# Rate-times-key products of scans 1 to 5 issued from GpSimd instead of VectorE

## The chip, the cores and the metric

The kernel runs on one core of one Trainium2 chip. The metric is the device time of one execution in microseconds (us), lower is better. A core has five engines that run their own instruction streams and wait for each other by semaphores: TensorE (PE, with weight loads shown as PEld), VectorE (DVE), ScalarE (ACT), GpSimd (POOL) and SyncE (SP).

## The reference, cut to what matters

One sampler step of a two-layer backbone: 128 context tokens and 256 latent tokens go through attention, a gated MLP, a bidirectional RWKV-7 mixer and a mixture of experts. The change touches the RWKV-7 mixer alone:

```python
def wkv_scan(s0, r, w, k, v, kk, a, reverse):
    def step(s, inp):
        r_t, w_t, k_t, v_t, kk_t, a_t = inp
        sa = jnp.einsum('bhij,bhj->bhi', s, -kk_t)
        s = s * w_t[:, :, None, :] + sa[..., None] * (kk_t * a_t)[:, :, None, :] + v_t[..., None] * k_t[:, :, None, :]
        return s, jnp.einsum('bhij,bhj->bhi', s, r_t)
...
for d in range(2):
    w_d = jnp.exp(-DECAY_SCALE * jax.nn.sigmoid(P['rwkv_w0'][l, d] + jnp.dot(jnp.tanh(xw[:, :, d]), P['rwkv_w2'][l, d])))
    a_d = jax.nn.sigmoid(P['rwkv_a0'][l, d] + jnp.dot(xa[:, :, d], P['rwkv_a2'][l, d]))
    k_d = heads(kr * (1 + (a_d - 1) * P['rwkv_k_a'][l]))
    s_fin, o_d = wkv_scan(s_init[d], r_h, heads(w_d), k_d, v_h, kk, heads(a_d), reverse=(d == 1))
    bonuses.append(jnp.sum(r_h * k_d * P['rwkv_r_k'][l], axis=-1, keepdims=True) * v_h)
```

`k_d`, the key times a rate made from `a_d`, is what the changed instructions compute. It enters the scan, and its sum over both directions enters the bonus.

## The kernel before, in words

The order of all work is written out by hand, one stream per engine, inside a loop over the two layers. Every instruction goes through a helper (`InOrder`) that makes the engine wait for its own previous instruction too. All matmuls of PE are issued in one helper and so have line L1463; transposes of keys have L1726.

The scan over 384 tokens is done in blocks of 128 tokens. `SCANS = [(0,0),(1,0),(0,1),(1,2),(0,2),(1,1)]` lists six scans of one layer as (direction, block). Each scan n inverts a triangular system in six levels (lv 0 to 5, two halves g each), and it is pipelined by one scan: while scan n is inverted, the inputs of scan n+1 are made. The operands are tiles of 128 partitions x 512 (four groups of 128 tokens): `SG` (decays first, later the rates of the keys), `SA` (rates), `CUM` (decay sums and their exponentials), `K_`, `R_` (convolved keys and queries, parts of `CV`), `KK` (normalised keys), `KS` (sum over directions of `k_d`), `KA` (scaled keys), `AR` and `BE` (queries and updates, two buffers).

What each engine does in scan n, in its order:

- POOL masks a block per level and half (L549, 12 a scan, 128x256). Level 0 waits for ACT's copies of the block grams (`gb_ready`, L757); later levels wait for PE (`y_filled`). After the sixth level POOL has nothing until the next scan's level 0.
- ACT copies PSUM results (L768, L779, L780, L791, L757, L761, L750), makes the decays (L697), rates (L704), exponentials (L711 to L714) and, in level 4, the rates of the keys into `SG` (`key_rates`, L719, four instructions), whose last one sets `exp_ready` to 2n+2.
- DVE subtracts each level's step (`invert`, L1148, L1145 for level 0), masks grams (L1132, L1134), and after level 4 makes the inputs of scan n+1: `scale_removal` L1076, `scale_queries` L1080, `scale_updates` L1084 and L1085. Then come `invert(n, 5, 0)` and `invert(n, 5, 1)` (L1148 twice), then `rate_keys` L1089, `scale_keys` (L1094 add, or L1096 copy where the block is seen for the first time, then L1099). Its next instruction is `cross_blocks` L1110, which waits for PE.
- PE runs `level_y` and `level_x` of the levels, `turn_keys` (L1726), `residue(n)` and then `block_grams(n+1)`, which waits for `queries_ready` (L1085) and for all `invert` of scan n.

The product L1089 waits for `exp_ready`, L1099 waits for `tm_filled` (the previous `KA` has been turned) and sets `keys_ready`. Who waits for `keys_ready`: `pair_grams(n+1, 0)` on PE in level 2 of the next scan, and ACT's `decays(n+2)` (L697), which writes `SG` again in level 1 of the next scan.

Of the kernel before, what the change touches and what calls it, by code (L numbers as in the profile page):

```python
# [21 lines left out]
ALU = mybir.AluOpType  # L22
# [3 lines left out]
P = 128  # L26
# [81 lines left out]
CV_AT = [0, 129, 257]  # L108
# [5 lines left out]
SCANS = [(0, 0), (1, 0), (0, 1), (1, 2), (0, 2), (1, 1)]  # L114


def program(nc, xT, weights, params, rows, consts, yT, new_k, new_v, new_s, depth=DEPTH):
    h2_dram = nc.dram_tensor("h2_rows", (T, D), F32).ap()
    y_dram = nc.dram_tensor("y_rows", (T * TOP_K, D), F32).ap()
    with ExitStack() as ctx:  # L120
# [90 lines left out]
        CV = at(ARENA - 12 * CVW, 12, CVW)  # L211
# [3 lines left out]
        KS = at(B1, QT, CVW); B1 += QT * CVW  # L215
        BES = at(B1, 2, 512); B1 += 1024
        SG = at(B1, QT, P); B1 += 512
        SA = at(B1, QT, P); B1 += 512
        CUM = at(B1, QT, P); B1 += 512
# [3 lines left out]
        KA = at(B1, QT, P); B1 += 512  # L223
# [98 lines left out]
        def lsem(name):  # L322
# [21 lines left out]
        wa_filled, decay_ready, rate_ready, cum_ready, exp_ready = (  # L344
            lsem(n) for n in ("wa_filled", "decay_ready", "rate_ready", "cum_ready", "exp_ready"))
        keys_ready = lsem("keys_ready")
        tm_filled, tm_ready = lsem("tm_filled"), lsem("tm_ready")
# [68 lines left out]
        def arrive(eng):  # L416

            eng.drain().then_inc(arrived, 1)
# [108 lines left out]
        @block.gpsimd  # L527
        def _(eng):
            do0 = InOrder(eng, pool_ready)
            for i, v in enumerate((EPS, 1e-12, GN_EPS, 0.0)):  # L530
                do0(eng.memset(epscol[:, i:i + 1], v))
            do0(eng.memset(csil[:, 2 * KD:2 * KD + 30], 0.0))

            eng.wait_ge(const_landed, 32)
            with eng.Fori(0, depth) as layer:
                do = InOrder(eng, pool_step)

                eng.wait_ge(h_ready, KD)
                for col in (0, 1 + CTX, 2 + T):
                    do(eng.memset(RAW[:, :, col:col + 1], 0.0), raw_zeroed)  # L540
                for n, (d, c) in enumerate(SCANS):
                    for lv in range(LEVELS):
                        for g in range(2):
                            if lv == 0:
                                eng.wait_ge(gb_ready, 4 * n + 2)
                            if n or lv:
                                eng.wait_ge(y_filled, 2 * LEVELS * n + 2 * lv + g - 1)
                            m = CON["level"] + (d * LEVELS + lv) * HALF_P
                            do(eng.tensor_tensor(BL[:, g, :].rearrange("p (u t) -> p u t", u=4), GB[:, 4 * g:4 * g + 4, :],  # L549
                                                 con[:, None, m:m + HALF_P].to_broadcast([P, 4, HALF_P]), ALU.mult), block_ready)  # L550

                for t in range(NT):
                    eng.wait_ge(sg_ready, 2 * t + 2)
                    if t:
                        eng.wait_ge(sht_filled, t)
                    do(eng.tensor_tensor(sh_hid, sh_gated, sh_upped, ALU.mult), sh_hid_ready)
                    if t == 0:
                        do(eng.memset(ROWS_IN[0], 0.0), blank)
                        do(eng.memset(more_w[0], 0.0), blank)

                def gather(i):
                    c = SEQ[i]
                    if i >= X_RING:
                        eng.wait_ge(xt_filled, i - X_RING + 1)
                    eng.indirect_dma_start(ROWS_IN[i % X_RING], None, h2_dram, bass.IndirectOffsetOnAxis(from_row[:, c:c + 1], 0),  # L565
                                           bounds_check=T - 1, oob_is_err=False).then_inc(xg_landed[i % X_RING], 16)

                eng.wait_ge(list_ready, 1)
                eng.wait_ge(h2_written, 16 * NT)
                for i in range(X_RING):  # L570
                    if i:
                        do(eng.memset(ROWS_IN[i], 0.0), blank)
                    gather(i)
                eng.wait_ge(sg_ready, 2 * NT)
                do(eng.memset(more_w[2], 0.0), blank)
                gather(X_RING)
                eng.wait_ge(list_ready, 2)

                def send(i):
                    c = SEQ[i]  # L580
                    eng.wait_ge(yo_act, i + 1)
                    eng.wait_ge(yo_dve, i + 1)
                    eng.indirect_dma_start(y_dram, bass.IndirectOffsetOnAxis(to_row[:, c:c + 1], 0), YO[:, i % 2, :], None,  # L583
                                           bounds_check=T * TOP_K - 1, oob_is_err=False).then_inc(y_sent[i % 2], 16)

                for i in range(PAIRS):
                    if i + X_RING + 1 < PAIRS:
                        gather(i + X_RING + 1)
                    if i:
                        send(i - 1)  # L590
                send(PAIRS - 1)
                arrive(eng)
                depart(eng, "pool", layer)
# [313 lines left out]
        def _(eng):  # L907
# [4 lines left out]
            with eng.Fori(0, depth) as layer:  # L912
                do = InOrder(eng, dve_step)
# [94 lines left out]
                R_, K_, V_ = CV[:, 0:4, :], CV[:, 4:8, :], CV[:, 8:12, :]  # L1008
                W1 = CVW - 1
                for u in range(24 + 9):  # L1010
# [10 lines left out]
                    if u < 24:  # L1021
                        n = P if u % NT == 0 else T
# [4 lines left out]
                    if 1 <= u <= 24:  # L1027
                        w = u - 1
                        n = P if w % NT == 0 else T
# [38 lines left out]
                def at_scan(n):  # L1068
                    a = CV_AT[SCANS[n][1]]
                    return slice(a, a + P)  # L1070
# [13 lines left out]
                    do(eng.tensor_tensor(BE, SA, CUM, ALU.mult))  # L1084
                    do(eng.tensor_tensor(BE, BE, KK[:, :, at_scan(n)], ALU.mult), queries_ready)  # L1085

                def rate_keys(n):
                    eng.wait_ge(exp_ready, 2 * n + 2)
                    do(eng.tensor_tensor(SG, SG, K_[:, :, at_scan(n)], ALU.mult))  # L1089

                def scale_keys(n):
                    KSn = KS[:, :, at_scan(n)]
                    if SCANS[n][1] in [x[1] for x in SCANS[:n]]:
                        do(eng.tensor_tensor(KSn, KSn, SG, ALU.add))  # L1094
                    else:
                        do(eng.tensor_copy(KSn, SG))  # L1096
                    if n:
                        eng.wait_ge(tm_filled, n)
                    do(eng.tensor_tensor(KA, SG, CUM, ALU.mult), keys_ready)  # L1099

                def centre_state(n):
# [58 lines left out]
                scale_removal(0)  # L1160
                scale_queries(0)
                scale_updates(0)
                rate_keys(0)
                scale_keys(0)
                eng.wait_ge(modb_filled, MOD_B + 1)
                do(eng.tensor_copy(next_mod[:, :, :], ps[:, 3, 0:6 * MOD_A].rearrange("p (m g) -> p m g", g=2)), modb_ready)
                def bonus(j):
# [4 lines left out]
                for n in range(len(SCANS)):  # L1172
                    more = n + 1 < len(SCANS)
                    if n:
                        cross_blocks(n - 1)
                    invert(n, 0, 0)
                    invert(n, 0, 1)

                    invert(n, 1, 0)
                    invert(n, 1, 1)  # L1180
                    if n:
                        leave_scan(n - 1)
                    if more:
                        for j in range(QT):
                            sum_decays(n + 1, j)

                    mask_grams(n, 0)
                    invert(n, 2, 0)
                    if more:
                        centre_decays(n + 1)  # L1190
                    invert(n, 2, 1)
                    if more:
                        decays_before(n + 1)
                    else:
                        for j in range(QT):
                            for (a, b), o in zip(GROUPS, (0, 129)):
                                do(eng.scalar_tensor_tensor(K_[:, j, a:b], R_[:, j, o:o + b - a], v_("r_k", j),
                                                            KS[:, j, o:o + b - a], ALU.mult, ALU.mult), bonus_ready)

                    mask_grams(n, 1)  # L1200
                    invert(n, 3, 0)
                    invert(n, 3, 1)
                    mask_grams(n, 2)
                    mask_grams(n, 3)
                    if not more:
                        bonus(0)

                    invert(n, 4, 0)
                    invert(n, 4, 1)
                    if more:  # L1210
                        scale_removal(n + 1)
                        scale_queries(n + 1)
                        scale_updates(n + 1)
                    else:
                        bonus(1)

                    invert(n, 5, 0)
                    if not more:
                        bonus(2)
                    invert(n, 5, 1)  # L1220
                    if more:
                        rate_keys(n + 1)
                        scale_keys(n + 1)
                    else:
                        bonus(3)
                cross_blocks(len(SCANS) - 1)
                leave_scan(len(SCANS) - 1)
# [102 lines left out]
                n = NT * TOP_K  # L1330
# [938 lines left out]
```

## Time and profile before

| what | value |
|---|---|
| median of 3 runs | 2417.54 us (2414.14 to 2419.82) |
| profiled execution | 2419.57 us, its span 2417.8 us |
| PE busy | 2169.4 us (90%) |
| DVE busy | 1120.7 us (46%) |
| ACT busy | 722.1 us (30%) |
| POOL busy | 331.3 us (14%) |
| mean granted TensorE clock | 0.938 of full speed |
| the six scans of layer 0, of layer 1 | 302 to 500 us, 1489 to 1690 us of the span |

The span is what the trace covers; the profiled execution's time lies 1.8 us above it, and 2.0 us above the median. Times in the trace are counted from the span's start. The chip's two clock levels for TensorE, 1.2 and 2.4 GHz, show as a granted clock of 0.50 and 1.00 in a stretch that lies wholly at one.

### The profile page before, as it was taken

How to read it: one execution, taken by the hardware profiler on the slowest of the kernel's cores; microseconds unless marked ns; L12 is line 12 of the kernel's file. 1: busy time of each engine (PE TensorE's matmuls, PEld its weight loads, DVE VectorE, ACT ScalarE, POOL GpSimd, SP SyncE). 2: the span in 40 equal slices, each digit the busy share in tenths (PEclk: the TensorE clock that was granted, in tenths of full speed). 3: DMA queues.
4: the chain of work that ended last, by engine and by line, in shares of the span. 5: the costliest groups of instructions: out<-in, count | busy, mean ns of one | idle time of the engine just before them, and what ended most of it. 6: DMA issues, size and time to landing. Idle time of an engine off the chain costs nothing.

```text
span 2417.8 us, 49506 instructions
## 1 busy us (share of the span) xinstructions
PE 2169.4 (90%) x20482; PEld 1616.8 (67%) x20482; DVE 1120.7 (46%) x1883; ACT 722.1 (30%) x1280; POOL 331.3 (14%) x375
## 2 busy tenths in 40 slices
PE   4999989979998889999779998998799888999996
PEld 3996578857877645555479856886588774555554
DVE  1457776636324522222363676766533463222224
ACT  3423554413213112222143245543222231212121
POOL 0000022200000223332100001221000003223220
PEclk7998998979998999999889988998899989999998
DMA  7334600002235499999552345000024336898976
GB/s 297 125 121 151 245 39 7 3 1 105 105 116 198 162 356 345 351 344 362 236 204 105 133 179 189 4 7 3 27 105 157 114 147 264 334 356 314 357 299 279
DMA packets 69269, 437.94 MB, mean 181 GB/s; under 512 B 23856, under 2 KB 26800, under 8 KB 37424
## 3 DMA queue, kind: packets, MB, share of 16 engines
q1 hardware_dynamic: 37504, 381.94, 40.8%
q0 software_dynamic: 28800, 37.83, 4.7%
q10 hardware_dynamic: 2736, 14.94, 1.5%
q8 instruction: 165, 2.70, 0.5%
q14 instruction: 64, 0.52, 0.1%
HBM read 546.03 MB, written 57.93 MB: 250 GB/s over the span
## 4 chain that ended last, share of the span: by engine, by line
PE 69%; DMA 14%; DVE 10%; ACT 3%; issue 3%; SPq 0%; POOL 0%; ACTq 0%; DVEq 0%; POOLq 0%
PE ps L1463 45%; PE ps L2063 10%; DMA y_rows<-arena,mat 9%; PE ps L2086 6%; PE ps L2050 3%; DMA h_room<-weights 2%; PE ps L1982 2%; DVE W_lo L448 1%; DMA arena<-y_rows 1%; DMA slot<-weights 1%; PE ps L2001 1%; DVE arena L1236 1%; DVE arena L1148 1%; PE ps L2073 1%; DVE arena L1394 1%
## 5 line engine op out<-in xcount | busy, mean ns | idle before, releaser
L1463 PE MATMUL ps<-arena 64*64 64x64 f32 (+5 forms) x8512 | 384.1, 244 | 55.7 <-issue 19.6
L1463 PEld LDWEIGHTS ps<-arena 64*64 64x64 f32 (+3 forms) x8512 | 317.3, 147 | 115.4 <-issue 50.2
L1463 PE MATMUL ps<-H_hi,W_lo 128*128 128x384 f32 x768 | 267.2, 348 | 28.4 <-DVE H_lo L946 25.0
L2063 PE MATMUL ps<-arena 128*64 128x256 f32 x1408 | 268.4, 386 | 20.7 <-DMA h_room<-weights 16.7
L1463 PE MATMUL ps<-H_lo,W_hi 128*128 128x384 f32 x768 | 261.4, 340 | 0.0
L1463 PE MATMUL ps<-H_hi,W_hi 128*128 128x384 f32 x768 | 261.3, 340 | 0.0
L442 ACT ACTIVATE W_hi<-slot 128x3072 fp32r<-128x3072 f32 x44 | 121.9, 2771 | 375.1 <-DMA slot<-weights 168.6
L2063 PEld LDWEIGHTS ps<-arena 128*64 128x64 f32 x1408 | 155.4, 138 | 99.2 <-issue 23.1
L448 DVE TENSOR_TENSOR W_lo<-slot,W_hi 128x3072 fp32r<-128x3072 f32 x44 | 147.8, 3358 | 142.9 <-ACT W_hi L442 142.6
L549 POOL TENSOR_TENSOR arena<-arena,con 128x256 f32<-128x256 f32 x144 | 105.2, 730 | 759.4 <-ACT arena L757 578.2
L1368 DVE COPY arena<-ps 128x512 f32<-128x512 f32 x100 | 69.2, 692 | 243.9 <-DMA y_rows<-arena,mat 177.9
L2063 PE MATMUL ps<-h_room,arena 128*64 128x256 f32 x768 | 179.7, 388 | 0.0
L1463 PEld LDWEIGHTS ps<-H_hi,W_lo 128*128 128x128 f32 x768 | 146.4, 191 | 32.4 <-DVE W_lo L448 30.2
L2086 PE MATMUL ps<-arena,mat 128*64 128x512 f32 x352 | 142.0, 614 | 13.7 <-DVE mat L1384 13.7
L1375 DVE SCALAR_TENSOR_TENSOR mat<-mat,ps 128x128 f32<-128x128 f32 x100 | 34.7, 347 | 257.5 <-ACT mat L885 257.5
L1463 PEld LDWEIGHTS ps<-H_lo,W_hi 128*128 128x128 f32 x768 | 146.4, 191 | 2.2 <-issue 0.6
L1463 PEld LDWEIGHTS ps<-H_hi,W_hi 128*128 128x128 f32 x768 | 146.0, 190 | 0.0
L583 POOL DMA_INDIRECT y_rows<-arena,mat x100 | 100.5, 1005 | 305.7 <-DVE arena L1368 285.7
L863 ACT ACTIVATE arena<-ps 128x512 f32<-128x512 f32 x100 | 59.7, 597 | 258.3 <-DMA y_rows<-arena,mat 186.1
L565 POOL DMA_INDIRECT arena<-h_rows,mat x100 | 101.7, 1017 | 231.6 <-PE ps L2050 212.1
L1463 PE MATMUL ps<-branches,slot 128*128 128x384 f32 x384 | 126.4, 486 | 0.0
L2063 PE MATMUL ps<-slot,arena 128*64 128x256 f32 x640 | 126.1, 386 | 0.0
(282 smaller groups left out, 3651.6 us busy)
## 6 DMA issues: line engine op xcount, KB each, us to landing
slot<-weights SPq DMA_DIRECT2D x130, 1536.0 KB, 7.1
arena<-weights SPq DMA_DIRECT2D x92, 1536.0 KB, 10.5
h_room<-weights ACTq DMA_DIRECT2D x48, 1536.0 KB
branches<-weights ACTq DMA_DIRECT2D x24, 1536.0 KB
arena<-y_rows SPq DMA_DIRECT2D x8, 1536.0 KB, 17.7
slot<-y_rows SPq DMA_DIRECT2D x4, 1536.0 KB, 8.1
mat<-params SPq DMA_DIRECT2D x3, 1664.0 KB, 10.7
h_room<-weights SPq DMA_DIRECT2D x2, 1536.0 KB, 26.1
```

What stands on the lines that cost most here:

```text
L442: do(eng.activation(W_hi[m % 2][:, :], w, ACT.Copy), hi_ready)
L448: do(eng.tensor_tensor(W_lo[m % 2][:, :], slot[n % SLOTS][:, :], W_hi[m % 2][:, :].bitcast(F32), ALU.subtract), slot_taken[n % SLOTS], n / ...
L549: do(eng.tensor_tensor(BL[:, g, :].rearrange("p (u t) -> p u t", u=4), GB[:, 4 * g:4 * g + 4, :], con[:, None, m:m + HALF_P].to_broadcast( ...
L565: eng.indirect_dma_start(ROWS_IN[i % X_RING], None, h2_dram, bass.IndirectOffsetOnAxis(from_row[:, c:c + 1], 0), bounds_check=T - 1, oob_i ...
L583: eng.indirect_dma_start(y_dram, bass.IndirectOffsetOnAxis(to_row[:, c:c + 1], 0), YO[:, i % 2, :], None, bounds_check=T * TOP_K - 1, oob_ ...
L863: eng.activation(YO[:, i % 2, 0:512], ps[:, 6, :], ACT.Copy).then_inc(yo_act, 1)
L1368: eng.tensor_copy(YO[:, i % 2, 512:1024], ps[:, 7, :]).then_inc(yo_dve, 1)
L1463: mm = eng.matmul(*args, **kw)
L1982: mm = eng.matmul(ps[:, 2 + t % 2, x * 256:(x + 1) * 256], H2[:, k, t * P:(t + 1) * P], ring[x][:, k * 256:(k + 1) * 256], start=(k == 0), ...
L2050: mm = eng.transpose(ps[:, k // 4, (k % 4) * P:(k % 4 + 1) * P], ROWS_IN[i % X_RING][:, k * P:(k + 1) * P], ident)
L2063: mm = eng.matmul(ps[o, 2 + i % 2, 0:256], XT[:, i % 2, k, o], w[h][0][:, k * 256:(k + 1) * 256], start=(k == 0), stop=(k == KD - 1))
L2086: mm = eng.matmul(ps[o, 6 + q, :], hidT[:, i % 2, o], w[h][0][:, 2 * D + q * 512:2 * D + (q + 1) * 512], start=True, stop=True)
```

## The change

For scans 1 to 5 the product, the sum (or copy) and the scaling are issued by POOL, right after the twelve masks of the scan before, and no longer by DVE. Scan 0 stays on DVE (`first_keys`). `keys_ready` of scans 1 to 5 is set by POOL, and DVE waits for the last of them once, in scan 5, ahead of the bonus. The instructions, their operands and shapes are the same.

```diff
@@ gpsimd
+                def rate_and_scale_keys(n):
+                    c = SCANS[n][1]
+                    tokens = slice(CV_AT[c], CV_AT[c] + P)
+                    eng.wait_ge(exp_ready, 2 * n + 2)
+                    do(eng.tensor_tensor(SG, SG, CV[:, 4:8, tokens], ALU.mult))
+                    if c in [x[1] for x in SCANS[:n]]:
+                        do(eng.tensor_tensor(KS[:, :, tokens], KS[:, :, tokens], SG, ALU.add))
+                    else:
+                        do(eng.tensor_copy(KS[:, :, tokens], SG))
+                    eng.wait_ge(tm_filled, n)
+                    do(eng.tensor_tensor(KA, SG, CUM, ALU.mult), keys_ready, n + 1)
                 for n, (d, c) in enumerate(SCANS):
...
+                    if n + 1 < len(SCANS):
+                        rate_and_scale_keys(n + 1)
@@ vector
-                def rate_keys(n):
-                    eng.wait_ge(exp_ready, 2 * n + 2)
-                    do(eng.tensor_tensor(SG, SG, K_[:, :, at_scan(n)], ALU.mult))
-
-                def scale_keys(n):
-                    KSn = KS[:, :, at_scan(n)]
-                    if SCANS[n][1] in [x[1] for x in SCANS[:n]]:
-                        do(eng.tensor_tensor(KSn, KSn, SG, ALU.add))
-                    else:
-                        do(eng.tensor_copy(KSn, SG))
-                    if n:
-                        eng.wait_ge(tm_filled, n)
+                def first_keys():
+                    eng.wait_ge(exp_ready, 2)
+                    do(eng.tensor_tensor(SG, SG, K_[:, :, at_scan(0)], ALU.mult))
+                    do(eng.tensor_copy(KS[:, :, at_scan(0)], SG))
                     do(eng.tensor_tensor(KA, SG, CUM, ALU.mult), keys_ready)
...
                     else:
+                        eng.wait_ge(keys_ready, len(SCANS))
                         for j in range(QT):
...
                     invert(n, 5, 1)
-                    if more:
-                        rate_keys(n + 1)
-                        scale_keys(n + 1)
-                    else:
+                    if not more:
                         bonus(3)
```

On POOL, at the end of scan 0 and the start of scan 1 of a layer, the stream before is this (`arena` is the large on-chip buffer that holds all tiles named above, `con` the constants; L549 is the mask):

```order
L549 TENSOR_TENSOR arena<-arena,con 128x256 [waits y_filled,block_ready] x10
L549 TENSOR_TENSOR arena<-arena,con 128x256 [waits y_filled,gb_ready,block_ready] x2
L549 TENSOR_TENSOR arena<-arena,con 128x256 [waits y_filled,block_ready] x10
```

Now it is this (the mask is on L562 of the changed file, the three new instructions on L546, L548 or L550, and L552):

```order
L562 TENSOR_TENSOR arena<-arena,con 128x256 [waits y_filled,block_ready] x10
L546 TENSOR_TENSOR arena<-arena 128x512 [waits exp_ready,block_ready]
L548 TENSOR_TENSOR arena<-arena 128x4x128 [waits pool_step]
L552 TENSOR_TENSOR arena<-arena 128x512 [waits tm_filled,pool_step]
L562 TENSOR_TENSOR arena<-arena,con 128x256 [waits y_filled,gb_ready,keys_ready]
L562 TENSOR_TENSOR arena<-arena,con 128x256 [waits y_filled,gb_ready,block_ready]
L562 TENSOR_TENSOR arena<-arena,con 128x256 [waits y_filled,block_ready] x10
```

Three instructions have come between the last mask of one scan and the first mask of the next; the first of them waits for ACT's `exp_ready`.

On DVE, at the same place, the stream before is this, from the first input of scan 1 to the product and its followers, with the copy of the transition from scan 1 to scan 2 as the example:

```order
L1085 TENSOR_TENSOR arena<-arena 128x512 [waits dve_step]
L1148 TENSOR_TENSOR arena<-arena,ps 128x2x256 [waits xy_filled,queries_ready]
L1148 TENSOR_TENSOR arena<-arena,ps 128x2x256 [waits xy_filled,inv_ready]
L1089 TENSOR_TENSOR arena<-arena 128x512 [waits exp_ready,inv_ready]
L1096 COPY arena<-arena 128x4x128 [waits dve_step]
L1099 TENSOR_TENSOR arena<-arena 128x512 [waits tm_filled,dve_step]
```

Now it is this (L1091, L1095, L1099 and L1100 of the changed file are the old L1076, L1080, L1084 and L1085; L1155 is the old L1148, L1117 the old L1110):

```order
L1091 TENSOR_TENSOR arena<-arena 128x4x128 [waits exp_ready,rate_ready,inv_ready]
L1095 TENSOR_TENSOR arena<-arena 128x4x128 [waits dve_step]
L1099 TENSOR_TENSOR arena<-arena 128x512 [waits dve_step]
L1100 TENSOR_TENSOR arena<-arena 128x512 [waits dve_step]
L1155 TENSOR_TENSOR arena<-arena,ps 128x2x256 [waits xy_filled,queries_ready]
L1155 TENSOR_TENSOR arena<-arena,ps 128x2x256 [waits xy_filled,inv_ready]
L1117 TENSOR_TENSOR arena<-arena,ps 64x512 [waits cross_filled,inv_ready]
```

The three instructions behind the last `invert` are gone, and the next instruction on DVE is the one that waits for PE. The order on PE and ACT is the same as before.

## Rows read from the trace of the kernel before

**Rows 1.** The page, part 4: the chain that ended last, shares of the span.

```profile
PE 69%; DMA 14%; DVE 10%; ACT 3%; issue 3%; SPq 0%; POOL 0%; ACTq 0%; DVEq 0%; POOLq 0%
```

**Rows 2.** That chain, end of scan 0, layer 0: start us, length us, engine, tile, line.

```profile
325.76 0.70 DVE arena L1076
...
329.39 0.70 DVE arena L1148
...
330.22 6.42 PE ps L1463 x180
```

**Rows 3.** Timeline of DVE, same place: start, length, ..., [idle before <- releaser].

```profile
327.94 0.69 DVE L1085 TENSOR_TENSOR arena<-arena 128x512 f32<-128x512 f32 x1
328.67 1.41 DVE L1148 TENSOR_TENSOR arena<-arena,ps 128x512 f32<-128x512 f32 x2
...
334.40 0.69 DVE L1110 TENSOR_TENSOR arena<-arena,ps 64x512 f32<-64x512 f32 x1 [2.15 <-PE ps L1463]
```

**Rows 4.** Timelines of PE, ACT and POOL, same place.

```profile
330.22 1.92 PE L1463 MATMUL ps<-arena 64*64 64x64 f32 x64 [0.55 <-DVE arena L1148]
...
323.54 2.07 ACT L719 ACTIVATE arena<-arena,small,vec 128x128 f32<-128x128 f32 x4
...
331.48 0.80 ACT L757 ACTIVATE arena<-ps 128x256 f32<-128x256 f32 x2 [0.90 <-PE ps L1463]
...
321.54 1.53 POOL L549 TENSOR_TENSOR arena<-arena,con 128x256 f32<-128x256 f32 x2 [2.62 <-PE ps L1463]
332.41 1.52 POOL L549 TENSOR_TENSOR arena<-arena,con 128x256 f32<-128x256 f32 x2 [9.34 <-ACT arena L757]
```

**Rows 5.** Timelines of DVE and POOL in scan 3, layer 0 (narrow windows).

```profile
413.66 1.23 DVE L1057 TENSOR_TENSOR_SCAN arena<-con,arena 128x128 f32<-128x128 f32 x2
...
414.92 0.88 DVE L1057 TENSOR_TENSOR_SCAN arena<-con,arena 128x128 f32<-128x128 f32 x2
...
419.39 0.88 DVE L1066 TENSOR_TENSOR arena<-arena 128x512 f32<-128x512 f32 x1
...
413.85 0.75 POOL L549 TENSOR_TENSOR arena<-arena,con 128x256 f32<-128x256 f32 x1 [0.97 <-PE ps L1463]
...
418.99 0.73 POOL L549 TENSOR_TENSOR arena<-arena,con 128x256 f32<-128x256 f32 x1 [4.39 <-PE ps L1463]
```

**Rows 6.** Timelines of DVE and POOL in the routing stage, layer 0.

```profile
802.62 1.74 DVE L1287 TENSOR_TENSOR arena<-arena,branches 128x384 f32<-128x384 f32 x3
...
803.95 1.01 POOL L556 TENSOR_TENSOR mat<-mat 128x256 f32<-128x256 f32 x1 [4.69 <-issue]
```

**Rows 7.** Line L1148 on DVE, whole span: count, duration ns min/median/max, first and last start.

```profile
L1148 DVE TENSOR_TENSOR arena<-arena,ps x120: 686/686/690, 309.1 to 1696.7; 128x512 f32<-128x512 f32 x120
```

**Rows 8.** Instructions by line and form, POOL: count, busy us, mean ns, idle before.

```profile
L575 POOL MEMSET h_room<- 128x3072 f32 x2 | 5.3, 2672 | 0.0
...
L572 POOL MEMSET arena<- 128x1024 f32 x4 | 3.9, 968 | 0.0
```

**Rows 9.** Timelines, end of scan 3 (PE, DVE) and of scan 4 (ACT, DVE), layer 0.

```profile
432.38 0.44 PE L1463 MATMUL ps<-mat,arena 64*128 64x64 f32 x4
...
433.34 0.44 PE L1463 MATMUL ps<-mat,arena 64*128 64x64 f32 x4
...
431.46 1.41 DVE L1148 TENSOR_TENSOR arena<-arena,ps 128x512 f32<-128x512 f32 x2
...
461.13 2.08 ACT L719 ACTIVATE arena<-arena,small,vec 128x128 f32<-128x128 f32 x4
...
464.28 0.69 DVE L1076 TENSOR_TENSOR arena<-arena 128x512 f32<-128x512 f32 x1
```

**Rows 10.** Windows: length, busy of PE, PEld, DVE, ACT, POOL, granted clock, DMA share, GB/s.

```profile
391.50:431.46 39.96, 37.23 (x813) 32.56 (x812) 23.77 (x40) 18.09 (x38) 8.74 (x12) 0.83 0.01 3
...
1576.89:1612.69 35.80, 33.03 (x812) 28.45 (x811) 23.85 (x40) 18.09 (x38) 8.75 (x12) 0.95 0.01 3
...
1636.00:1639.00 3.00, 2.88 (x86) 2.72 (x82) 2.57 (x5) 2.77 (x6) 1.10 (x2) 0.58 0.01 3
```

More of the change, by code:

```diff
@@ L1162, in _ @@
                 scale_updates(0)
-                rate_keys(0)
-                scale_keys(0)
+                first_keys()
                 eng.wait_ge(modb_filled, MOD_B + 1)
```

## The prediction

> **What bounds the kernel now.** I read the page first, then the chain that ended last around one change of scans, then the timelines of the engines there. The page says that PE carries 69% of the chain and DVE 10% [rows 1]; POOL has no share. So POOL has room, but the question is what stands on the chain at the ten places (five changes of scan in each of two layers) where three instructions move.
>
> At the first of them the chain runs through DVE: L1076, L1080, L1084, L1085, the last two `invert` (L1148), and then PE's `block_grams` at 330.22 [rows 2]. The reader is to see that the four inputs of the next scan and both `invert` are on the chain back to back. The moved instructions are not on it: they start when the two L1148 are done (328.67 + 1.41), and after them DVE sits idle for 2.15 us until PE lets L1110 go at 334.40 [rows 3]. What they cost before is therefore nothing. PE, done with scan 0, had waited 0.55 us for the last L1148 [rows 4]: DVE comes last there, and whatever makes it later makes the scan longer.
>
> **What the removal gives.** DVE loses 0.69 + 0.69 (or a copy) + 0.69, some 2.1 us a change of scan, all of it in front of that 2.15 us wait. L1110 waits for PE's work on top of the `block_grams` that start at 330.22, so DVE would only wait 4.3 us in place of 2.15. Gain: 0. The consumers of `keys_ready` come later (the next scan's level 1 on ACT, level 2 on PE), so an earlier or a slightly later `keys_ready` moves nothing either. The one new wait of DVE, in scan 5 for the last `keys_ready`, is met a whole scan ahead: 0.
>
> **What POOL has to do, and when.** L719's fourth instruction ends at 323.54 + 2.07 = 325.61; a hop from ACT to POOL takes 0.13 us (L757 ends at 331.48 + 0.80 = 332.28, L549 starts at 332.41) [rows 4]. So POOL's product starts at 325.74, after its last mask (321.54 + 1.53 = 323.07) and 6.7 us ahead of its next (332.41). Three instructions of some 1.3 us fit into that, so POOL's own order delays nothing by itself. But 325.74 is also the very moment at which DVE starts L1076 (325.76). For 3 us after that both engines work on operands in on-chip memory.
>
> **What happens when they do.** The trace has small cases of it. L1066, a 128x512 product with both inputs in on-chip memory like L1076, takes 0.69 us alone. At 419.39 it took 0.88: POOL's mask ran from 418.99 to 419.72, and L1066 ended 0.55 us after that [rows 5]. The other way round, POOL's L556 (128x256, as large as a mask that takes 0.73) started at 803.95 under three L1287 of DVE that ended at 804.36, took 1.01, and ended 0.60 after them [rows 6]. So one instruction waits for all of the other, and only some 0.13 us of its own start-up is covered. And POOL gets its turn between two instructions of DVE: of four L1057 the pair with a mask beside it took 1.23 us and the pair without one 0.88, while the mask took 0.75 [rows 5]. DVE's `invert`, one of whose inputs is in PSUM, is not in this: all 120 of L1148 took 686 to 690 ns, whatever POOL did beside them [rows 7].
>
> **Price of one POOL instruction between two of DVE's.** After DVE lets go, POOL needs 0.60 for 256 columns [rows 6], so twice that, 1.20, for 512 columns. Bounds: the 0.60 may hold a fixed part as a memset does (1024 to 3072 columns cost 1.704 us [rows 8], 0.83 ns a column, which leaves 0.11 us), so 0.11 + 2 x 0.49 = 1.09 below; twice a whole mask, 1.46, above. Then DVE needs 0.55 in place of its usual spacing of 0.72 (325.76 to 327.94 are three of them). One product of POOL makes DVE's row later by 1.20 + 0.55 - 0.72 = 1.03 us. For the copy no row exists: below is a memset's rate, 512 x 0.83 ns = 0.43, above is a product's 1.20; I take 0.50, near the memset, since it has one input to fetch, so 0.50 - 0.17 = 0.33 us.
>
> The Trainium skill, "GPSIMD Engine Reference", section 3.1 (Elementwise, side-by-side cycle accounting), states 4497 ns for a 2048-column two-input add on GpSimd; an estimate from that page's figure is 1.1 us for 512 columns, start-up and all, where doubling the mask's 0.73 gives 1.46 and the rows above 1.20 after a release. By it each of the 26 products of POOL would cost DVE some 0.2 us less, and the sum below would be some 14 us where the rows give 18.8. Its section 4.1 advises VectorE for exactly such two-input work.
>
> **DVE's delay at each change of scan.** All three POOL instructions fall ahead of L1085: POOL, DVE, POOL, DVE, POOL, DVE. Whoever comes first at 325.75, DVE ends L1085 later by three of these prices.
> - Scan 0 to 1 (add): 3 x 1.03 = 3.1 us. PE waits for DVE there already, so all of it is on the chain.
> - Scan 1 to 2 (copy): 1.03 + 0.33 + 1.03 = 2.4, all on the chain (scan 1 has the same short `residue` as scan 0, so PE waits for DVE there too).
> - Scans 2 to 3, 3 to 4, 4 to 5: `residue` has twice the matmuls, four rounds of 0.96 us of which the last starts at 433.34 and so ends at 434.30 [rows 9]. DVE's last `invert` ends at 431.46 + 1.41 = 432.87, plus 0.14 for the hop. PE comes 1.3 us after DVE, and that much delay is free. Scan 2 to 3 (copy): 2.4 - 1.3 = 1.1. Scan 3 to 4 (add): 3.1 - 1.3 = 1.8. Scan 4 to 5 (add): ACT is early, POOL starts at 461.13 + 2.08 + 0.13 = 463.34, 0.94 ahead of L1076 [rows 9], so all but 0.2 to 0.4 of its first product lies beside `invert`: 0.3 + 2 x 1.03 - 1.3 = 1.0.
>
> Sum a layer: 3.1 + 2.4 + 1.1 + 1.8 + 1.0 = 9.4 us; two layers 18.8 us.
>
> **The clock.** PE's pauses grow to some 3.7 and 3.0 us at the first two changes of scan. Low PE stretches in the inner levels are sometimes followed by a lower granted clock: after one, 1636 to 1639 had 0.58 [rows 10]. What it costs: the same change of scan took 39.96 us at 0.83 in layer 0 and 35.80 at 0.95 in layer 1; 39.96 x 0.17 = 6.8 against 35.80 x 0.05 = 1.8 us of full clock withheld, so 4.2 us of time for 5.0 us withheld. A fall like the one at 1636 withholds 3 x 0.42 = 1.3 us there and some more behind it; at that ratio I take 1.4 us. I count it at two of the four long pauses: 2.8 us.
>
> Sum: 18.8 + 2.8 = 21.6 us. Against the profiled execution's 2419.57 that is 2441.2; the median of the runs shown is 2.0 us lower, so I forecast 2417.54 + 21.6 = **2439.1 us**, 0.9% slower.
>
> **Rivals.**
> 1. DVE keeps its turn (not slower). If DVE's four instructions, 0.03 us apart, leave POOL no opening, POOL starts only at 328.63 and ends at 328.63 + 1.20 + 2 x (1.32 + 0.08) = 332.6, 0.2 us after its next mask is due. It decides by who is served in a gap of 0.03 us. For it: in the routing stage POOL waited out a row of DVE's. Against it: it had started in the last of that row, and between the L1057 POOL did get in. Price: 0 to 0.2 us x 6 adds; time 2417.5 to 2418.7.
> 2. The freed 2.1 us come forward (faster). DVE would have to be what L1110 waits for. Price: 10 x 2.1 = 21 us less, 2396. Against: that wait is for PE [rows 3].
> 3. The clock falls at all ten places, at some for as long as in the slow row of [rows 10]. Price: 18.8 + 10 x 1.4 to + 4 x 4.2 + 6 x 1.4, so 2450 to 2462. For: the fall at 1636 came in a scan of the same make [rows 10]. Against: six of the ten new pauses are only 1 to 2 us long by the sum above, and the new pause comes after PE's densest stretch.
>
> **How the numbers follow.** The forecast has 0.74, rival 1 has 0.08, rival 2 has 0.03, rival 3 has 0.13; 0.02 is left for a change that costs nothing for a reason that I don't see. Low end of the forecast: POOL's product 1.09 (price 0.92), copy 0.43, no fall of the clock: 2.8 + 2.1 + 0.8 + 1.5 + 0.8 = 8.0 a layer, 16 us, 2433.5; some 4 us less if clock falls that the run before had in the scans stay away, 2429. High end: product 1.46 and copy 1.20 (prices 1.29 and 1.03): 3.9 + 3.6 + 2.3 + 2.6 + 1.6 = 14.0 a layer, 28.0 us, 2445.5; with falls at all four long pauses 5.6 more, 2451. Range 2429 to 2452, which leaves out the faster and unmoved cases and most of rival 3. Two times closer than 0.2% (4.8 us) can't be told apart here. Faster by more: 0.03. Within: 0.10. Slower by more: 0.87.
>
> **What would show it.** In the profile after, the old L1076, L1080 and L1084 should take about 1.2 to 1.8 us in place of 0.69 where POOL works beside them, POOL's products 1.3 to 1.9, and PE's wait for the last `invert` at the first change of scan should be near 3.7 us in place of 0.55. L1148 should keep its length. If the four inputs keep 0.69 us, rival 1 holds or there is no such contention, and the forecast is wrong; if the scans grow by much more than 10 us a layer with the four inputs as forecast, look at the granted clock.

## The result, and the profile after

The changed kernel takes 2468.78 us (median of 4 runs, 2464.50 to 2472.64) where the kernel before takes 2418.68 us beside it (4 runs, 2414.14 to 2420.03): 50 us more, ratio 1.0196 with a 95% interval of 1.0171 to 1.0221. It lies above the forecast range. The profiled execution took 2464.50 us, the fastest of the four, 44.9 us more than that of before. Nearly all of it lies in the scans: from the first input of scan 1 to the first of the products L1197 (now L1204) in scan 5, layer 0 takes 179.91 us in place of 162.51 and layer 1 takes 184.77 in place of 158.48, 43.7 us together.

Part 1 of its page (busy time, share of the span, instructions):

```profile
PE 2189.6 (89%) x20482; PEld 1640.3 (67%) x20482; DVE 1126.0 (46%) x1853; ACT 721.8 (29%) x1280; POOL 372.7 (15%) x405
```

DVE issues 30 instructions fewer and is busy for 5 us more; POOL is busy for 41 us more. The timelines of DVE and POOL at the first change of scan, to be read against [rows 2] to [rows 4] (L1091, L1095, L1099, L1100, L1155, L1117 are the old L1076, L1080, L1084, L1085, L1148, L1110):

```profile
323.54 1.72 DVE L1091 TENSOR_TENSOR arena<-arena 128x512 f32<-128x512 f32 x1
325.29 1.56 DVE L1095 TENSOR_TENSOR arena<-arena 128x512 f32<-128x512 f32 x1
326.88 1.64 DVE L1099 TENSOR_TENSOR arena<-arena 128x512 f32<-128x512 f32 x1
328.56 0.69 DVE L1100 TENSOR_TENSOR arena<-arena 128x512 f32<-128x512 f32 x1
329.28 1.41 DVE L1155 TENSOR_TENSOR arena<-arena,ps 128x512 f32<-128x512 f32 x2
337.80 0.69 DVE L1117 TENSOR_TENSOR arena<-arena,ps 64x512 f32<-64x512 f32 x1 [7.11 <-PE ps L1467]
...
323.53 1.18 POOL L546 TENSOR_TENSOR arena<-arena 128x512 f32<-128x512 f32 x1 [2.69 <-ACT arena L734]
324.79 1.51 POOL L548 TENSOR_TENSOR arena<-arena 128x512 f32<-128x512 f32 x1
326.38 1.60 POOL L552 TENSOR_TENSOR arena<-arena 128x512 f32<-128x512 f32 x1
```

POOL, DVE, POOL, DVE, POOL, DVE: here the first three inputs take 1.56 to 1.72 us in place of 0.69, the fourth, with POOL done, 0.69 again. From the start of the first to the end of the last it is 5.71 us in place of 2.87, so DVE comes 2.84 us later; L1155, with an input in PSUM, keeps its 1.41 for two. DVE then waits 7.11 us for PE, more than the 4.3 us that its shorter stream explains. The second input of change 1 to 2, where POOL's second instruction is a copy:

```profile
363.01 0.98 DVE L1095 TENSOR_TENSOR arena<-arena 128x512 f32<-128x512 f32 x1
...
362.49 0.96 POOL L550 COPY arena<-arena 128x512 f32<-128x512 f32 x1
```

The next views show why DVE's wait is so long. PE's wait for DVE, at changes 0 to 1, 1 to 2 and 4 to 5 of layer 0:

```profile
330.84 2.96 PE L1467 MATMUL ps<-arena 64*64 64x64 f32 x64 [3.39 <-DVE arena L1155]
...
367.98 2.25 PE L1467 MATMUL ps<-arena 64*64 64x64 f32 x60 [2.78 <-DVE arena L1155]
...
482.22 3.33 PE L1467 MATMUL ps<-arena 64*64 64x64 f32 x64 [1.46 <-DVE arena L1155]
```

The 64 matmuls of the first row took 1.92 us before [rows 4], now 2.96. The windows of 11 us behind the last `invert` of a scan (length, busy of PE, PEld, DVE, ACT, POOL, granted clock, DMA share, GB/s), changes 0 to 1, 1 to 2, 3 to 4 of layer 0 and 0 to 1 of layer 1:

```profile
330.76:341.76 11.00, 10.92 (x200) 10.61 (x200) 2.07 (x3) 3.01 (x7) 3.27 (x5) 0.53 0.01 3
367.90:378.90 11.00, 10.92 (x200) 10.61 (x200) 2.05 (x3) 3.08 (x7) 3.35 (x5) 0.54 0.01 3
...
445.96:456.96 11.00, 10.88 (x304) 9.51 (x304) 3.28 (x5) 6.38 (x14) 4.36 (x6) 1.00 0.01 3
...
1531.03:1542.03 11.00, 10.91 (x192) 10.60 (x194) 2.06 (x3) 2.67 (x6) 2.91 (x4) 0.50 0.01 3
```

and the same windows of the kernel before, changes 0 to 1 and 2 to 3 of layer 0:

```profile
330.14:341.14 11.00, 10.88 (x324) 10.24 (x326) 5.49 (x8) 6.64 (x15) 4.36 (x6) 1.00 0.02 4
...
392.98:403.98 11.00, 11.00 (x174) 10.35 (x171) 3.15 (x5) 2.89 (x7) 2.17 (x3) 0.55 0.01 1
```

PE is as busy as before, but does 200 matmuls where it did 324: it runs at the lower of its two levels, 1.2 GHz, for nearly all of the 11 us. Before, one of the ten windows (the second one shown) was at 0.55 and nine at 1.00. After, nine are between 0.50 and 0.69 and one at 1.00.

### The profile page after: what moved, and what is told of

Read it like the earlier page. It is cut to its first block, busy times and chain, and to the rows that moved or that the text cites. A ratio compares the mean times of both kernels' runs of the same rounds, so it can differ in the third digit from the quotient of the medians.

```text
span 2462.7 us, 49508 instructions
## 1 busy us (share of the span) xinstructions
PE 2189.6 (89%) x20482; PEld 1640.3 (67%) x20482; DVE 1126.0 (46%) x1853; ACT 721.8 (29%) x1280; POOL 372.7 (15%) x405
## 4 chain that ended last, share of the span: by engine, by line
PE 64%; DMA 15%; DVE 13%; ACT 3%; issue 3%; SPq 0%; POOL 0%; ACTq 0%; DVEq 0%; POOLq 0%
PE ps L1467 43%; DMA y_rows<-arena,mat 11%; PE ps L2067 8%; PE ps L2090 5%; PE ps L2054 2%; DMA h_room<-weights 2%; PE ps L1986 2%; DMA slot<-weights 2%; DVE arena L1155 1%; DVE W_lo L448 1%; DMA arena<-y_rows 1%; PE ps L2005 1%; DVE arena L1240 1%; DVE arena L1099 1%; DVE arena L1398 1%
## 5 line engine op out<-in xcount | busy, mean ns | idle before, releaser
L1467 PE MATMUL ps<-arena 64*64 64x64 f32 (+5 forms) x8512 | 400.1, 250 | 73.9 <-issue 20.1
L1467 PEld LDWEIGHTS ps<-arena 64*64 64x64 f32 (+3 forms) x8512 | 334.0, 152 | 132.7 <-issue 70.4
L562 POOL TENSOR_TENSOR arena<-arena,con 128x256 f32<-128x256 f32 x144 | 105.2, 731 | 730.6 <-ACT arena L772 526.9
```

The lines of the kernel that those rows point to most:

```text
L1467: mm = eng.matmul(*args, **kw)
```

## The experiments

All are compared with the kernel before on the same chip. Two theories stood against each other. **A**: POOL's reads hold up DVE's inputs, PE pauses for DVE, and the clock falls behind the pause. **B**: beyond the delay, the loss comes from POOL's instructions as such or from keys that are ready at another time.

### Is it POOL's work beside DVE's inputs?

**e1: POOL waits for DVE's fourth input.** In the changed kernel:

```diff
                     eng.wait_ge(exp_ready, 2 * n + 2)
+                    eng.wait_ge(queries_ready, n + 1)
                     do(eng.tensor_tensor(SG, SG, CV[:, 4:8, tokens], ALU.mult))
```

> The changed kernel, but POOL's first product also waits for DVE's fourth input (queries_ready), so that it works only while DVE runs invert and waits for PE. Theory A (the three POOL instructions hold up three of DVE's inputs on the port both use, PE pauses, and the granted clock falls after the pause): all of the loss goes, 2415 to 2422 us, the four inputs back at 0.69 us, PE's wait at the first change of scan back at 0.55 us. Theory B (the loss beyond the delay is made by POOL's instructions as such, or by keys that are ready later): the time stays above 2445 us.

Measured: 2421.55 us against 2421.48, ratio 0.9998 (0.9971 to 1.0026). POOL's three instructions, then PE's wait, same place:

```profile
325.79 1.18 POOL L547 TENSOR_TENSOR arena<-arena 128x512 f32<-128x512 f32 x1 [5.73 <-DVE arena L1101]
327.05 1.19 POOL L549 TENSOR_TENSOR arena<-arena 128x512 f32<-128x512 f32 x1
328.31 1.26 POOL L553 TENSOR_TENSOR arena<-arena 128x512 f32<-128x512 f32 x1
...
327.21 1.92 PE L1468 MATMUL ps<-arena 64*64 64x64 f32 x64 [0.54 <-DVE arena L1156]
```

The same work in the same engine, begun 3.0 us after DVE's first input (322.75 in this run) and not together with it, costs nothing. B falls: POOL does the keys, the keys are ready even later than in the changed kernel, and the whole loss is gone. Nothing is gained either, as the removal was forecast to give.

**e11: POOL reads constants at that place; the keys stay on DVE.** In the kernel before, behind the masks of a scan:

```diff
+                    if n + 1 < len(SCANS):
+                        eng.wait_ge(exp_ready, 2 * n + 4)
+                        for _ in range(3):
+                            do(eng.tensor_tensor(at(B1, 512), con[:, 0:512], con[:, 512:1024], ALU.mult))
```

> The kernel before, keys and all else as they were, plus three products of constants (128x512, result read by nobody) on POOL at the place of the moved instructions. Theory A: POOL's reading beside DVE's four inputs is all that is needed: the inputs take 1.6 to 1.7 us, and the time is that of the changed kernel, 2455 to 2475 us. If moving the keys themselves (their place, their readiness) matters: near the kernel before, 2415 to 2425 us.

**e12: POOL writes there and reads nothing.**

```diff
+                        for _ in range(6):
+                            do(eng.memset(at(B1, 512), 0.0))
```

> The same with six memsets of 128x512 on POOL (some 0.5 us each, 3 us together), which write and read nothing. If DVE's second input is what waits for POOL: the four inputs keep 0.69 us and the time stays, 2415 to 2425 us. If any work of POOL holds DVE up: 2445 us or more.

Measured: e11 2476.50 us against 2420.32, ratio 1.0227 (1.0170 to 1.0284); e12 2420.26 us, ratio 0.9993 (0.9974 to 1.0011). DVE's first three inputs and POOL in e11:

```profile
325.69 1.80 DVE L1080 TENSOR_TENSOR arena<-arena 128x512 f32<-128x512 f32 x1
327.53 1.64 DVE L1084 TENSOR_TENSOR arena<-arena 128x512 f32<-128x512 f32 x1
329.20 1.64 DVE L1088 TENSOR_TENSOR arena<-arena 128x512 f32<-128x512 f32 x1
...
325.68 4.61 POOL L554 TENSOR_TENSOR arena<-con 128x512 f32<-128x512 f32 x3 [2.68 <-ACT arena L723]
```

and in e12:

```profile
324.53 0.69 DVE L1080 TENSOR_TENSOR arena<-arena 128x512 f32<-128x512 f32 x1
325.25 0.69 DVE L1084 TENSOR_TENSOR arena<-arena 128x512 f32<-128x512 f32 x1
...
324.50 3.44 POOL L554 MEMSET arena<- 128x512 f32 x6 [2.66 <-ACT arena L723]
```

Three reading products on POOL are all that it takes to make the changed kernel's loss, with no key moved. Memsets for 3.44 us at the same place leave DVE's inputs at 0.69. So it is POOL's reading, not POOL's being busy. The Trainium skill, "SBUF — State Buffer", section "SBUF: two separate sides", says that a DVE instruction with two inputs in SBUF (the on-chip memory of all these tiles) and a GpSimd instruction that reads SBUF lock each other out: whichever starts first has the ports that they share for its whole instruction. These runs agree, with 0.69 us beside the memsets against 1.64 to 1.80 beside the reads.

**e5: one POOL instruction beside DVE.** As e1, with the wait behind the first product:

```diff
                     do(eng.tensor_tensor(SG, SG, CV[:, 4:8, tokens], ALU.mult))
+                    eng.wait_ge(queries_ready, n + 1)
```

> The changed kernel, with only POOL's first product let in beside DVE's inputs; its second and third instruction wait for the fourth input (queries_ready). Theory A: one of DVE's inputs is held up, 1.0 us later at the first two changes of scan, hidden by the 1.3 us of slack at the other three: 4 x 1.0 = 4 us of delay, 2423 us if the clock keeps its level behind a pause of 1.5 us, up to 16 us more if it falls at the first two changes of scan (2439 us). If the loss were not port by port, it would stay near that of the changed kernel or vanish altogether.

Measured: 2434.72 us against 2423.19, ratio 1.0040 (1.0023 to 1.0057); the profiled execution, 2438.68 us, is the slowest of its ten. DVE's first two inputs and PE's wait at the first change of scan, and the 11 us behind changes 0 to 1 of layer 0 and 1 to 2 of layer 1:

```profile
329.86 1.72 DVE L1092 TENSOR_TENSOR arena<-arena 128x512 f32<-128x512 f32 x1
331.61 0.69 DVE L1096 TENSOR_TENSOR arena<-arena 128x512 f32<-128x512 f32 x1
...
335.34 2.36 PE L1468 MATMUL ps<-arena 64*64 64x64 f32 x64 [1.57 <-DVE arena L1156]
...
335.26:346.26 11.00, 10.92 (x236) 10.33 (x240) 2.07 (x3) 4.04 (x9) 5.53 (x7) 0.69 0.01 3
...
1563.85:1574.85 11.00, 10.88 (x325) 10.26 (x327) 3.43 (x5) 6.22 (x13) 4.95 (x7) 1.00 0.02 4
```

One instruction of POOL, one input held up, 1.03 us: the price of the forecast (that the digits agree is chance, the changed kernel has 0.87 to 1.03). Four such delays are 4 us at most. The other 6 to 8 us fit the clock, which fell behind three of the four pauses of this length (0.69, 0.54, 0.69 in the 11 us behind them, 1.00 behind the fourth) and once at change 3 to 4 of layer 0 (0.53), but no run takes the two apart here.

### Is it the pause that costs, whoever makes it?

**e2 and e3: DVE late without POOL.** The kernel before, with k = 4 and k = 2:

```diff
                     BE = BE2[n % 2]
+                    for _ in range(k if n else 0):
+                        do(eng.tensor_tensor(BE, SA, CUM, ALU.mult))
                     do(eng.tensor_tensor(BE, SA, CUM, ALU.mult))
```

> The kernel before, with DVE's first product for the updates of scans 1 to 5 made five times in place of once (the same values written again): DVE is 4 x 0.72 = 2.9 us later, POOL does nothing new. Theory A: 2.9 us at the first two changes of scan of a layer and some 1.6 at the other three give 2 x (5.8 + 4.8) = 21 us, and the granted clock falls after the pauses as in the changed kernel, some 4 us each at most of ten places: 2450 to 2475 us. Theory B: the delay alone, 2435 to 2443 us, with the clock as in the kernel before.

> The same with two repeats, DVE 1.45 us later. Both theories: delay 4 x 1.45 + 6 x 0.15 = 6.7 us, 2425 us, if the clock keeps its level after a pause of 2.0 us; theory A allows more, up to 4 us for each of the four longer pauses (2442 us), if the clock falls there too. It shows whether half the delay costs half the loss or much less.

Measured: e2 2476.76 us against 2421.48, ratio 1.0239 (1.0201 to 1.0278); e3 2446.16 us, ratio 1.0098 (1.0067 to 1.0128). PE's wait and the 11 us behind it at the first change of scan in e2:

```profile
336.28 3.33 PE L1465 MATMUL ps<-arena 64*64 64x64 f32 x64 [3.45 <-DVE arena L1150]
...
336.20:347.20 11.00, 10.91 (x202) 10.46 (x202) 4.12 (x6) 2.74 (x7) 3.23 (x5) 0.55 0.01 1
```

and in e3 at the first two changes of scan of layer 0:

```profile
332.62 1.92 PE L1465 MATMUL ps<-arena 64*64 64x64 f32 x64 [1.99 <-DVE arena L1150]
...
332.54:343.54 11.00, 10.88 (x324) 10.25 (x326) 5.49 (x8) 6.23 (x13) 4.36 (x6) 1.00 0.02 4
364.98:375.98 11.00, 10.92 (x198) 10.61 (x200) 3.83 (x6) 2.84 (x7) 3.11 (x5) 0.53 0.01 3
```

A DVE that is 2.9 us late by its own work costs 55 us, as much as the changed kernel. Of that, the delay itself is some 20: PE's waits for DVE at the five changes of layer 0 are 3.45, 3.45, 1.15, 1.55 and 1.55 us, 10 more than before, and 3.45, 3.45, 1.32, 1.55 and 1.45 us in layer 1, 10 more again. In e2 all ten windows lie at 0.50 to 0.69. In e3 the clock fell behind three of four pauses of 1.99 to 2.00 us, and not behind the fourth, shown here. So the same pause may or may not bring the fall. By PE's waits the delay of e3 is 4 x 1.45 = 5.8 us of its 25; the rest is not waiting for DVE.

**e4: PE kept busy in the pause.** The changed kernel, behind `residue(n)`:

```diff
+                def keep_busy(n):
+                    eng.wait_ge(tm_ready, 2 * n + 2)
+                    for _ in range((5, 4, 1, 1, 2)[n]):
+                        matmul(ps[:, 3, 0:3 * P], ident, con[:, 0:3 * P], start=True, stop=True)
```

> The changed kernel, with matmuls that nobody reads (128x384, 5, 4, 1, 1 and 2 of them at the five changes of scan) in PE's pause ahead of the block grams. Theory A: the delay stays (2.8 + 2.2 + 0.5 + 0.8 + 1.5 us a layer, 16 us in all), the falls of the clock behind the pauses go: 2428 to 2442 us, granted clock at 1.00 in the 9 us after the first change of scan. If the falls have another cause than PE's pause: 2460 us or more.

Measured: 2433.72 us against 2421.48, ratio 1.0061 (1.0037 to 1.0084): 12 us between the medians, 15 by the ratio. The matmuls in the pause (five calls, which the trace shows as ten instructions), the block grams behind them and the 11 us from there, first change of scan:

```profile
326.98 3.44 PE L1467 MATMUL ps<-con 128*128 128x384 f32 x10
330.53 1.92 PE L1467 MATMUL ps<-arena 64*64 64x64 f32 x64
...
330.45:341.45 11.00, 10.88 (x324) 10.25 (x326) 3.44 (x5) 6.23 (x13) 4.36 (x6) 1.00 0.02 4
```

DVE is as late as in the changed kernel, but the clock stays at 1.00 here (at none of the ten places is it under 0.84), the 64 matmuls take 1.92 us again, and some 70% of the loss is gone (1 - 0.0061/0.0196). What is left is about what the delay alone should cost, 16 us by PE's waits in the changed kernel. So of the 50 us some 12 to 16 are the hold-up and the rest is the clock.

### Is there a faster version?

The kernel before has PE pauses of its own. Five runs tried to use that, with none of POOL's change in them.

**e6** fills PE's pause ahead of `level_y(n, 2, 0)`:

```diff
+                def fill_pause(n):
+                    for _ in range((0, 1, 2, 3, 3, 0)[n]):
+                        matmul(ps[:, 2, 0:3 * P], ident, con[:, 0:3 * P], start=True, stop=True)
...
                         states(n - 1)
+                        fill_pause(n)
```

**e7** does that too and moves `scale_queries` behind the last `invert`:

```diff
                         scale_removal(n + 1)
-                        scale_queries(n + 1)
                         scale_updates(n + 1)
...
                     if more:
+                        scale_queries(n + 1)
                         rate_keys(n + 1)
```

> The kernel before, with matmuls that nobody reads (1, 2, 3 and 3 of 128x384) in PE's pause between the states of the scan before and level 2, in scans 1 to 4. Theory A holds that pauses of PE are what makes the clock fall in the scans of the kernel before too: granted clock near 1.00 in scans 2 to 4 of both layers in place of 0.83 to 0.95, and 7 to 11 us less, 2408 to 2412 us. If the falls there have another cause, or the matmuls hold up level 2: 2418 to 2425 us.

> The same, and DVE's scale_queries moved behind the last invert, into the 2.15 us in which DVE waits (block grams do not read the queries). Theory A: the last invert comes up to 0.55 us earlier where PE waits for it (the first two changes of scan of a layer), 2.2 us less than the run above, 2406 to 2410 us; no more, since at the other changes PE comes last.

Measured: 2424.58 and 2424.45 us against 2423.19, ratios 1.0017 (0.9997 to 1.0037) and 1.0015 (0.9994 to 1.0036): no gain. In e6, from the end of scan 0 to that of scan 1 (one matmul call added), from the end of scan 2 to that of scan 3 (three calls), and the 11 us behind it; last the first of these stretches in the kernel before:

```profile
328.47:360.05 31.58, 28.92 (x778) 25.49 (x778) 23.05 (x38) 18.08 (x39) 8.74 (x12) 1.00 0.01 3
...
392.70:428.75 36.05, 33.95 (x820) 28.55 (x816) 23.54 (x40) 18.08 (x38) 8.72 (x12) 1.00 0.01 3
428.75:439.75 11.00, 11.00 (x174) 10.41 (x175) 3.91 (x6) 2.88 (x7) 2.64 (x4) 0.56 0.01 1
...
330.14:361.12 30.98, 28.08 (x776) 25.19 (x776) 23.00 (x38) 18.09 (x39) 8.72 (x12) 1.00 0.01 3
```

With the clock at 1.00 in both, the first stretch takes 31.58 us in place of 30.98: the matmuls stood in front of work that was ready, since the pause is ahead of level 3. The later stage has its clock held and still takes 36.05 us, where the same stage of layer 1 took 35.80 at 0.95 before [rows 10]. And the long fall came anyway, near 430.0, where PE's last wait (0.28 us) had ended at 420.70.

**e8** puts the matmuls ahead of level 3:

```diff
+                def fill_pause(n):
+                    eng.wait_ge(decay_ready, 4 * n + 8)
+                    for _ in range((1, 1, 2, 3, 3)[n]):
+                        matmul(ps[:, 5, 0:3 * P], ident, con[:, 0:3 * P], start=True, stop=True)
...
+                    if more:
+                        fill_pause(n)
                     level_y(n, 3, 0)
```

**e9** has e7's move of `scale_queries`, no matmuls, and this on DVE:

```diff
-                    mask_grams(n, 0)
                     invert(n, 2, 0)
+                    mask_grams(n, 0)
```

**e10** has the edits of e8 and e9 together, with 0, 0, 1, 2 and 2 matmuls.

> The kernel before, with matmuls that nobody reads (1, 1, 2, 3, 3 of 128x384, some 0.69 us each) in PE's pause ahead of level 3, which is where the trace of before has its pauses of 1.2 to 2.2 us; the run with them ahead of level 2 put them in front of work that was ready. If PE's pauses make the short falls behind them: granted clock 1.00 in level 3 to 5 of scans 2 to 4 and some 1.4 us less at each of five falls, 2411 to 2417 us against 2419 to 2423. The falls of 10 us that come without a pause may stay.

> The kernel before, with two moves on DVE: invert(n, 2, 0) ahead of mask_grams(n, 0), and scale_queries behind the last invert. Level 3 can start up to 0.5 to 1.1 us earlier in each of twelve scans, and the block grams up to 0.55 us earlier at four changes of scan: 6 to 14 us less, 2407 to 2416 us. If the next wait (level 3's second half, the masked grams) takes it back: 2417 to 2422 us.

> Both: the two moves on DVE and fewer matmuls in the pause that is left (0, 0, 1, 2, 2). If the clock and the order act apart: the gains add, 2402 to 2412 us; if the moves alone close the pause, the matmuls only hold level 3 up and it is no better than the run above.

Measured against 2416.22 us: e8 2410.81 (ratio 0.9987, 0.9964 to 1.0009), e9 2418.00 (0.9997, 0.9977 to 1.0017), e10 2420.53 (1.0015, 0.9998 to 1.0032). All three intervals hold 1: no version here is shown to beat the kernel before. Its own runs spread from 2399.94 to 2428.29 us in that comparison, which hides gains of the size that was looked for. In the trace of e8 the long fall came all the same, behind change 4 to 5 of both layers (0.55 in the 11 us behind it).

## Why the prediction was wrong

- **What the removal gives: 0.** Right. e1 makes the same move without the hold-up and has the time of before.
- **POOL between DVE's inputs, in turns.** Right, rival 1 is out: at the first change of scan L1091 to L1099 were each held up once. Price 1.03 us for a product: e5 has 1.03, and the change itself 0.87 to 1.03 (1.56 to 1.72 against 0.69). The copy was put at 0.33 us; L1095 beside it took 0.98, 0.29 more. The first product alone takes 1.18 us, near the 1.1 us that the forecast worked out from the Trainium skill's "GPSIMD Engine Reference", section 3.1, and not the 1.46 of two masks.
- **The delay on the chain: 18.8 us.** A little high. By PE's waits the layer 0 changes cost 3.39 - 0.55 = 2.84, 2.78 - 0.54 = 2.24, 0.52, 0.83 and 1.46 us (forecast 3.1, 2.4, 1.1, 1.8, 1.0), and the layer 1 changes 2.84, 2.24, 0, 1.50 and 1.42: some 16 us, and e4, with the clock held, has 15 left (9 to 20 by its interval). The head start of POOL that the forecast put at change 4 to 5 came in layer 0 at 3 to 4 (438.73 against DVE's 439.40), so these two came out the other way round.
- **The clock: 2.8 us. This step failed.** It was put as a fall at "two of the four long pauses" at 1.4 us each. Measured: nine of the ten windows had the clock down, against one before, and most stayed down for most of 11 us. Summed over the ten windows, 43 us of full clock were withheld after and 5 before; at the ratio of [rows 10], 0.83 us of time for each, that is an estimate of 32 us, where 44.9 - 16 = 29 us are to be explained. Both factors were too small. The number: all four long pauses had falls and not two, and the six pauses that the forecast called short had them too, five times of six. The price: it was taken from a fall of 3 us in the inner levels, while the row of 39.96 us in [rows 10], a fall right behind a change of scan, was the one from the place in question, and it cost 4.2 us.
- **Rival 3** named this mechanism, with 0.13 and 2450 to 2462 us. It is what happened, and the time is even above its end. What spoke against it, that six of the pauses are short, did not keep the clock up behind five of the six. It should have been the forecast, with PE's pause counted as dear in itself and not only as waiting.

What stays open: why the clock stays low for some 10 us behind a change of scan while PE is busy for 10.9 of 11, why one pause of 1.99 us brought it down and another did not, and what brings it down in scans 2 to 4 where PE's last wait lies over 7 us back (the kernel before at 394.0, last wait until 386.32; e6 at 430.0, last wait until 420.70). No run here tells these apart.

## What to carry to other kernels

Before moving an elementwise product from VectorE to GpSimd, look at what VectorE does at that moment: if it has two inputs in on-chip memory and stands on the chain, each GpSimd instruction that reads holds it up for its whole length, and a wait that puts GpSimd's work beside instructions with a PSUM input, or into VectorE's idle time, takes that away (e1). Price a new pause of TensorE also by what a fall of the clock has cost at the same place of the trace, since here the clock cost about twice what the waiting did. Work taken out of an idle stretch gives nothing.

## What was not expected of the hardware

- A fall of the clock lasts differently by place: some 3 us in the inner levels (1636.5 to 1639.4 in the kernel before), mostly some 10 us behind a change of scan (331.3 to 341.4 in the changed one), there with PE busy for 10.9 of 11 us in either kernel.
- Matmuls whose result nobody reads held the clock in a pause (3.44 us of them at the first change of scan), and at all ten places together they took a loss of 50 us to 12 to 15 us (e4 against the changed kernel).
- Six memsets on POOL, 3.44 us, left VectorE's two-input products at 0.69 us (e12); three products of constants made them 1.64 to 1.80 (e11).
